# One low-part pass of VectorE moved ahead, from between the merged tiles to between two gatings

## What was changed

VectorE's low part of unit 33, the second w_out unit, is made between the gating of the first moba output pair and that of the second. Before, it was made after the low part of the second merged pair. With it gone from there, the product and sum of the last merged pair (`merged_now(3)`) now stand directly behind the low part of the second pair, and ahead of the low part of the third.

```diff
             gated(O_RET + 3, 3, 0)
             gated(O_MOBA, 0, 8)
+            make_lo(*unit(U_MOBA + AHEAD))
             gated(O_MOBA + 1, 1, 8)
             merged_lo_of(0)
...
             merged_now(2)
             merged_lo_of(1)
-            make_lo(*unit(U_MOBA + AHEAD))
+            merged_now(3)
             merged_lo_of(2)
-            merged_now(3)
             merged_lo_of(3)
```

## What the kernel has to compute

```python
y_ret = ret @ w_ret_o[layer]
y_moba = from_heads(mo) @ w_moba_o[layer]
bg_r, bg_m = jnp.split(b_gate[layer], 2)
merged = jax.nn.sigmoid(gr + bg_r) * y_ret + jax.nn.sigmoid(gm + bg_m) * y_moba
x = x + merged @ w_out[layer]
h2 = rms_norm(x, norm2_g[layer])
x = x + jnp.square(jax.nn.relu(h2 @ w_up[layer])) @ w_down[layer]
```

## The kernel as it stood

| | before |
|---|---|
| median of three runs | 413.51 us |
| profiled execution, its own time | 413.04 us |
| its span in the trace | 411.2 us |
| TensorE (PE) busy | 401.5 us, 98% of the span |
| VectorE (DVE) busy | 273.6 us, 67% |
| ScalarE (ACT) busy | 209.5 us, 51% |
| GpSimd (POOL) busy | 40.5 us, 10% |
| mean granted clock of TensorE | 0.995 |
| low parts of whole units (L644) | 65 passes, 2381 ns mean |
| chain of work that ended last | 93% TensorE, 2% VectorE |

### Its profile

One profiled execution on the slowest core, in us unless ns is written; L12 is line 12 of the kernel. 1 busy time (PEld: TensorE's weight loads), 2 busy tenths in 40 slices (PEclk: granted clock), 3 DMA queues, 4 the chain that ended last, 5 costly groups with the idle time before them and its releaser, 6 DMA issues.

```text
span 411.2 us, 5442 instructions
## 1 busy us (share of the span) xinstructions
PE 401.5 (98%) x2144; PEld 343.1 (83%) x2144; DVE 273.6 (67%) x289; ACT 209.5 (51%) x264; POOL 40.5 (10%) x30
## 2 busy tenths in 40 slices
PE   7999999999999999999999999999999999999993
PEld 5888888887888888888988888888888888888882
DVE  5857765555877978557679798666556656655515
ACT  5875454433554664694347384344444334444414
POOL 0000870000032424200300000000000000000001
PEclk9999999999999999999999999999999999999998
DMA  8997755565425324846146469976655555550002
GB/s 306 419 417 277 294 190 191 180 231 178 156 104 178 129 102 127 335 122 221 69 131 237 152 210 267 338 301 205 204 179 172 179 194 193 204 204 0 0 0 103
DMA packets 21010, 79.17 MB, mean 193 GB/s; under 512 B 9728, under 2 KB 9984, under 8 KB 12544
## 3 DMA queue, kind: packets, MB, share of 16 engines
q1 hardware_dynamic: 20848, 78.91, 54.8%
q10 hardware_dynamic: 144, 0.02, 0.0%
HBM read 76.82 MB, written 2.10 MB: 192 GB/s over the span
## 4 chain that ended last, share of the span: by engine, by line
PE 93%; DVE 2%; DMA 2%; issue 1%; ACT 1%; POOL 1%; SPq 0%; POOLq 0%; DVEq 0%
PE pair L1024 34%; PE pair L1027 17%; PE pair L1056 13%; PE heads L1254 11%; PE work L1254 5%; PE retv L1254 5%; PE pair L1085 2%; DMA staged<-start_dram 2%; PE pair L1090 1%; PE heads L1117 1%; PE work L1136 1%; PE heads L1125 1%; DVE w_lo L644 1%; PE work L1143 0%; POOL qk L395 0%
## 5 line engine op out<-in xcount | busy, mean ns | idle before, releaser
L644 DVE TENSOR_TENSOR w_lo<-w_raw,w_hi 128x2048 fp32r<-128x2048 f32 x65 | 154.7, 2381 | 47.0 <-ACT w_hi L406 46.9
L406 ACT CAST w_hi<-w_raw 128x2048 fp32r<-128x2048 f32 x65 | 124.2, 1912 | 24.3 <-PE pair L1056 22.1
L1024 PE MATMUL pair<-act_b,w_hi 128*128 128x512 f32 x320 | 80.5, 391 | 0.0
L1024 PE MATMUL pair<-act_a,w_hi 128*128 128x512 f32 x272 | 70.6, 399 | 0.3 <-DVE staged L876 0.3
L1024 PEld LDWEIGHTS pair<-act_b,w_hi 128*128 128x128 f32 x320 | 58.1, 189 | 10.7
L1024 PEld LDWEIGHTS pair<-act_a,w_hi 128*128 128x128 f32 x272 | 48.9, 189 | 10.4 <-issue 1.2
L1056 PE MATMUL pair<-w_hi,act_a 128*128 128x512 f32 x160 | 49.7, 390 | 0.0
L1027 PEld LDWEIGHTS pair<-act_b,w_lo 128*128 128x128 f32 x320 | 44.2, 190 | 3.5
L1027 PE MATMUL pair<-act_b,w_lo 128*128 128x256 f32 x320 | 45.2, 282 | 0.0
L1254 PE MATMUL heads<-w_hi,act_c 128*128 128x512 f32 x128 | 42.2, 390 | 0.0
L1027 PEld LDWEIGHTS pair<-act_a,w_lo 128*128 128x128 f32 x272 | 37.6, 190 | 3.1
(11 more groups left out here) (122 smaller groups left out, 453.0 us busy)
## 6 DMA issues: line engine op xcount, KB each, us to landing
w_raw<-weights_dram SPq DMA_DIRECT2D x66, 1024.0 KB, 4.8
staged<-start_dram SPq DMA_DIRECT2D x4, 512.0 KB, 5.2
w_raw<-weights_dram SPq DMA_DIRECT2D x2, 512.0 KB, 8.2
nat_b<-x_dram SPq DMA_DIRECT2D x1, 1024.0 KB, 14.6
nat_b<-start_dram SPq DMA_DIRECT2D x1, 1024.0 KB, 7.1
turned_dram<-nat_a SPq DMA_DIRECT2D x4, 256.0 KB, 5.8
nat_b<-turned_dram SPq DMA_DIRECT2D x1, 1024.0 KB, 8.1
out_dram<-nat_b SPq DMA_DIRECT2D x4, 256.0 KB, 2.2
```

Of the source, the lines that this page charges most:

```text
L406: nc.scalar.copy(w_hi[:, slot, :], w_raw[:, slot, :]).then_inc(hi_made, 1)
L644: nc.vector.tensor_tensor(w_lo[:, slot, :], w_raw[:, slot, :], w_hi[:, slot, :].bitcast(F32), ALU.subtract).then_inc(lo_made, 1)
L1024: nc.tensor.matmul(into[:, :], view_hi[:, k, col:col + P], moving[:, k, :, :], start=(k == 0), stop=False)
```

## Measured

About level: a run takes 0.19% more time than it did.

| | before | after |
|---|---|---|
| median | 413.5 us (22 runs) | 414.07 us (22 runs) |
| ratio to before | | 1.0019 [1.0013, 1.0025] |
| span of the profiled execution | 411.2 us | 412.3 us |
| TensorE busy | 401.5 us | 402.7 us |

The changed kernel is 0.19% slower: 0.8 us by the ratio (0.5 to 1.0 us), 0.57 us between the two medians. That is inside the half per cent that the prediction took as no change, but clear of the noise.

The account below looks back on a forecast made before the run. The prediction took TensorE to bound the kernel: a new wait of +0.6 us less the old 0.3 us gives +0.3 us on 413.51 us, so 413.8 us, between 412.4 and 414.8 us, with chance 0.93 of staying within 0.5%.

Parts of the forecast that it names:

- the new wait: TensorE at the start of w_out, for the second merged pair's low part: 0 to 1.2 us, likeliest 0.6 us.
- the old one: TensorE's 0.3 us wait for the first product of the fourth merged tile pair; the move should remove it.
- three waits at the start: TensorE waits for VectorE three times at the start of the span; no size given.
- The 3.16 us: Time the same low-part pass took on VectorE where a GpSimd pass ran beside it; upper end for the moved pass.
- The path to TensorE: Second gating 1.0 to 1.9 us later, then GpSimd's second merge, then low part ready at 205.2 to 206.6 us.
- the prediction's 1.37 us: From the end of GpSimd's second merge until the low part of that merged tile is ready on VectorE: 1.37 us.
- strongest way to slower: Both merges held up, the second about 3.2 us instead of 1.8; TensorE waits 2.4 us, giving 415.6 us.
- The rest of the sum: Fourth product no longer late; units behind made earlier, for which TensorE never waited: no further gain.
- its rival: From the experiments: the pass exceeds its 1.39 us gap and pushes VectorE's list back whatever GpSimd does; no chance given.

## Review

### Why the prediction was right on the whole, and where it missed

The outcome: moving VectorE's 2.29 us low-part pass between the two gatings made the kernel 0.19% slower (ratio 1.0019 [1.0013, 1.0025], 413.5 to 414.07 us). The main cause is that the pass now runs beside GpSimd's first merge, which it holds up from 1.30 to 3.40 us. TensorE's first w_out matmuls hang on what follows that merge, and TensorE loses 1.29 us there; with the pass at its old place it lost 0.56 us. The difference is 0.73 us. These costs are differences of the time between two fixed copies of TensorE's outputs, one in the last moba unit and one behind the first w_out unit: 14.74 us before, 15.47 us after, and 14.18 us with the moved pass cut to 16 of its 2048 columns.

**The forecast of no change held.** It named 413.8 us, 0.3 us more than before, within 412.4 to 414.8 us. The median was 414.07 us. That it came so near is partly luck: the new wait and the old one, forecast at 0.6 and 0.3 us, cost 1.29 and 0.56 us. Both terms were about half of what they should be, and as they have opposite signs the errors partly cancel.

**The old wait goes: right, but worth twice as much.** The prediction counted the 0.3 us that the trace records as TensorE's wait for the fourth product. With the pass cut to 16 columns, TensorE took 14.18 us between the two copies, against 14.74 us in the kernel before: the old wait cost 0.56 us. The rows of before show this as well.

```profile
206.29 1.09 PE L1024 MATMUL pair<-act_a,w_hi 128*128 128x512 f32 x4
...
208.15 1.21 PE L1024 MATMUL pair<-act_a,w_hi 128*128 128x512 f32 x4 [0.29 <-DVE staged L876]
...
209.68 1.08 PE L1024 MATMUL pair<-act_a,w_hi 128*128 128x512 f32 x4
```

Such groups of four matmuls start 1.40 us apart where nothing is late (204.89, 206.29); the one that waits starts 1.86 us after its forerunner, and the next one 1.53 us after it, which is 0.59 us in all. Matmuls overlap in the trace: the recorded idle time of 0.29 us counts from the end of the matmuls ahead, while a group that nothing holds starts 0.17 us before that end, and the late group itself took 0.12 us longer. The prediction also named three waits at the start; there are four, as TensorE first waits 1.1 us for a tile of ones. It has no part in the sum.

**What the pass and GpSimd's merge do to each other: the wrong one was taken as the loser.** The prediction allowed the pass anything from 2.3 to 3.16 us, and priced the merge beside it at nothing. In the trace the pass started 0.04 us ahead, took 2.29 us, and the merge took 3.40 us. The 3.16 us were those of a pass at 159.24 us that started 0.27 us behind a GpSimd instruction. One pass earlier, the trace of before has the other case, with VectorE 0.16 us ahead:

```profile
153.10 3.27 POOL L380 TENSOR_TENSOR staged<-staged,rstd_row 128x512 f32<-128x512 f32 x1 [5.59 <-DVE staged L649]
...
152.94 2.28 DVE L644 TENSOR_TENSOR w_lo<-w_raw,w_hi 128x2048 fp32r<-128x2048 f32 x1
```

So both outcomes could be read before the change was made. That the hold-up lasts as long as the pass, and is no shared slowdown, is shown by a merge cut to 32 elements per partition (16 columns of two tiles), which took 2.35 us beside the pass and 0.26 us without it.

The Trainium skill says so in "SBUF — State Buffer", section "Who interferes with whom": a VectorE instruction with two SBUF inputs and a GpSimd instruction that reads SBUF exclude each other for a whole instruction, and whichever issues first goes first. The trace agrees: 3.40 us is about the 2.29 us of the pass and the 1.30 us of the merge, one behind the other. The same section has a VectorE instruction with at most one SBUF input, outside VectorE's faster two-port modes, free of this. Here too the trace agrees: the sum with one input in PSUM (L649) took its ordinary 0.68 us in the middle of the merge's 3.40 us, while the product with both inputs in SBUF behind it (L847) took 1.07 us instead of 0.69.

**The path to TensorE: this is the step that failed.** The prediction followed the second gating into GpSimd's second merge and on to the low part of the second merged pair, ready between 205.2 and 206.6 us. Counted from the same start as before, it was ready at 206.50 us (206.87 - 0.37), near the upper end, but by another way. The second merge ended at 204.02 us on that count and took its ordinary 1.29 us; the prediction's 1.37 us from there would have given 205.39 us, and no wait. The term of 1.37 us was 2.48 us. The first merge ended at 202.47 us, so the first pair's low part, which stands ahead of everything else in VectorE's list, started at 203.23 us. By then the second merge had begun, 0.13 us earlier, and VectorE took 1.71 us for it instead of 0.69. This made two outputs late, not one: the product that frees a PSUM buffer, and the second pair's low part. TensorE is recorded idle for 0.19 and 0.60 us, and it costs 1.29 us. The forecast had 0.6 us. Its strongest way to slower, a second merge of about 3.2 us and 415.6 us, had the hold-up on the wrong merge: the first one took 3.40 us. (By the prediction's own rows that way gives a wait of 2.5 us, not 2.4.)

**The rest of the sum: right.** That the fourth product would no longer be late, and that the earlier low part and load behind would bring nothing, both held. With the old order of the last merges put back the kernel took 413.94 us, as the changed kernel within the noise, and behind the first w_out unit it is 197.1 us to the end in the traces of before and after.

**What tells the cause from its rival.** If the pass merely overran its gap, GpSimd would not matter, and an even longer overrun would cost more. With the first merge cut to 16 columns and the pass where the change puts it, 0.94 of the 1.29 us went (14.53 us between the copies); the same cut in the kernel before moved that time by 0.03 us. The 0.35 us that stayed are the rival's share. With the pass one gating earlier still, where it overruns more but is over before the merge starts, the kernel took 413.04 us (ratio to before 0.9986 [0.9976, 0.9997]), and 14.58 us between the copies. Keeping the merge from being held up is not enough, though: with the pass made to wait for the merge the kernel took 414.72 us, with TensorE waiting 0.88 us earlier, for the second gating. The cost is that of both, one behind the other, at a place where TensorE soon wants what follows either of them. How the 0.94 us divides between the held merge and the turn that VectorE then lost to the second merge was not separated. The lost turn alone did not make TensorE wait: with the pass one gating earlier VectorE lost it too (1.71 us instead of 0.69), everything behind came 0.89 us sooner than in the changed kernel, and TensorE had no recorded wait there.

### What to carry to other kernels

Before a long pass is moved into an idle gap of one engine, look at what the other engine starts in the same moment: if VectorE's takes both inputs from SBUF and GpSimd's reads SBUF too, price them one behind the other, and follow what hangs on each of the two. Here a short instruction that came second paid the full length of the long one, however little it did (0.26 us became 2.35). Look in the trace of before for pairs of both orders, and not for one alone. A place where the pass ends before the partner starts can be better than one that fits the gap, and a wait that keeps the two apart at the same place only moved the cost here.

### What the runs showed of the hardware

Of a VectorE and a GpSimd instruction that both read their inputs from SBUF, the one that started first in the trace took its ordinary time, even with a lead of 0.04 us, and the other was held. With VectorE's low part of the first merged pair 0.04 us ahead of GpSimd's second merge, the low part took 0.69 us and the merge 1.81 us; with it 0.13 us behind, it took 1.71 us and the merge 1.29 us. A merge of 32 elements took 0.26 us alone and 2.35 us beside a pass of 2.29 us. The held instruction shows no idle time: its duration is longer. TensorE lost more than its recorded idle time to late operands: 0.56 us for a recorded 0.3 us, 1.29 us for a recorded 0.8 us in two waits, and 0.35 and 0.40 us with no recorded wait, in the kernels with the first merge cut and with the pass one gating earlier.
